# Output and down projections as seven block products, with the sums of blocks on VectorE

### What is the reference?

```python
merged = (jax.nn.sigmoid(ga) * jnp.einsum("bsc,cd->bsd", attn, w_attn_branch[l])
          + jax.nn.sigmoid(gc) * jnp.einsum("bsc,cd->bsd", conv, w_conv_branch[l]))
h = h + jnp.einsum("bsd,de->bse", merged, w_out[l])             # output projection: 512 x 1024 by 1024 x 1024
hn = rms_norm(h, ffn_norm[l])
up = causal_depthwise_conv(jnp.einsum("bsd,df->bsf", hn, w_up[l]), ffn_conv_w[l])   # 2 x 2816 columns
gate, val = jnp.split(up, 2, axis=-1)
h = h + jnp.einsum("bsf,fd->bsd", jax.nn.silu(gate) * val, w_down[l])   # down projection: 512 x 2816 by 2816 x 1024
...
return rms_norm(h, final_norm)
```

### What was edited?

The two products become Winograd's form of Strassen's scheme. The output projection is one group of 4 pairs of inner tiles, the down projection three groups of 8, 8 and 6 feature tiles (4, 4 and 3 pairs), each right behind its own up slots. Within a group tokens, inner tiles (even and odd) and columns are each cut in two, and seven products of 256 tokens x half the inner tiles x 512 columns take the place of eight. Each product has two parts `r` (row tiles of 128 tokens), and each part goes over two weight slots `s`.

Each group has 14 weight slots to split for 8 (6 a column half in the halves of before: 24 in all for the down projection, and now 42). Four of the seven weight operands are sums, formed from `X`, `Y` and `raw` by 8 subtractions (`wino_sums`, k = 0 to 3). For each pair of activation tiles four sums of 128 x 256 are formed (`sums_of`), and four more blocks are split (`summed`). After each part the bank is added to `H` (`wino`): 14 additions a group. The split of the third slot ahead stays the rule, with five rotating buffers.

```diff
 class Tensor
-            def wout(self, c, g, t):
...
-            def down(self, half, c, g, t):
...
+            def wino(self, G, p, r):
+                t, n = WBANKS[p][r], OPERAND[p]
+                W = GW if G else MW
...
+                    self.wait_ge("res", added(G, {3: 0, 4: 2, 5: 3, 6: 5}[p], r))     # p >= 3
+                at = 16 + 2 * FIRST_F[G] if G else 0
+                ts = slice(r * P, (r + 1) * P)
+                for s in range(2):
+                    i = unit(G, p, s)
+                    self.wait_ge("hi", i + 2)
+                    self.wait_ge("lo", i + 2)
+                    for m in range(2 * s, min(2 * s + 2, PAIRS[G])):
+                        self.wait_ge("gl", at + 4 * m + (1, 2, 3, 4, 4, 3, 2)[p])
+                        ws = slice((m % 2) * 512, (m % 2) * 512 + 512)
+                        f = self.mm3(ps[t][:, :], W[:, n, 0, m, ts], W[:, n, 1, m, ts], whi[BUF[i]][:, ws],
+                                     wlo[BUF[i]][:, ws], p < 3 and m == 0, m == PAIRS[G] - 1, True)
...
 class Vector
+            def wino(self, G, p, r):
+                half, c = INTO[p]
+                h = H[:, 2 * half + r, c * 512:c * 512 + 512]
...
+                self.e.tensor_tensor(h, ps[WBANKS[p][r]][:, :], h, ALU.add).then_inc(sems["res"], 1)
+            def sums_of(self, X, parity, at):
+                (a11, a21), (a12, a22) = ((X[:, i, 0, 0:256], X[:, i, 0, 256:512]) for i in range(2))
...
+                if parity == 0:
+                    self.subtract(s3, a11, a21, "ms")
+                else:
+                    self.subtract(s1, a21, a22, "ms", ALU.add)
+                    self.wait_ge("ms", at + 2)
+                    self.subtract(s2, s1, a11, "ms")
+                    self.wait_ge("ms", at + 3)
+                    self.subtract(s4, a12, s2, "ms")
+            def wino_sums(self, G, k):
+                for s in range(2):
+                    w = WIDTH[unit(G, 0, s)]
+                    x, y = XB[G][:, s, 0:w], YB[G][:, s, 0:w]
+                    if k == 0:
+                        self.wait_ge("wx", 16 * G + 16)
+                        self.wait_ge("wy", 16 * G + 16)
+                        self.subtract(y, y, x, "wt")
+                    elif k == 1:
...
+                        self.subtract(y, raw[LOAD_OF[unit(G, 4, s)] % NR][:, 0:w], y, "wt")
+                    elif k == 2:
...
+                        self.subtract(x, y, x, "wt")
+                    else:
...
+                        self.subtract(b, b, y, "wt")
+            def summed(self, X, part, W, m):
+                x, n = X[:, part, 1, :].rearrange("p (a t) -> p a t", a=2), 3 + 2 * part
+                self.e.tensor_tensor(W[:, n:n + 2, 1, m, :], x, W[:, n:n + 2, 0, m, :].bitcast(F),
+                                     ALU.subtract).then_inc(sems["gl"], 1)
...
 def stages(en):
+    def product(G, p, between=None):
+        u = unit(G, p, 0)
+        en.split_all(u + 4)
+        en.wino(G, p, 0)
+        if between:
+            between(0)
+        en.split_all(u + 5)
+        en.wino(G, p, 1)
+        if between:
+            between(1)
+
+    def group(G, sums):
+        en.wino_sums(G, 0)
+        product(G, 0, sums)
+        product(G, 1, lambda part: en.wino_sums(G, 1 if part == 0 else 2))
+        product(G, 2)
+        product(G, 3)
+        en.wino_sums(G, 3)
+
+    def group_normed(G, m, sums):
+        group(G, sums)
+        product(G, 4)
+        en.eps_on(m, 0)
+        en.eps_on(m, 1)
+        en.norm_rest(m, 0)
+        en.norm_rest(m, 1)
+        product(G, 5)
+        en.eps_on(m, 2)
+        en.eps_on(m, 3)
+        u = unit(G, 6, 0)
+        en.split_all(u + 4)
+        en.wino(G, 6, 0)
+        en.turn(m, 0)
+        en.turn(m, 1)
+        en.split_all(u + 5)
+        en.wino(G, 6, 1)
+        en.norm_rest(m, 2)
+        en.norm_rest(m, 3)
```

More of the change, by code:

```diff
@@ L27 @@
 SLOT_WOUT = 42
-SLOT_FFN = 50
-N_HALF = 22 + 12
-SLOT_B2 = SLOT_FFN + 2 * N_HALF
+N_UNITS = 14
+SLOT_FFN = SLOT_WOUT + N_UNITS
+TILES_OF = [0, 8, 8, 6]
+PAIRS = [4, 4, 4, 3]
+FIRST_F = [0, 0, 8, 16]
+UNIT0 = [SLOT_WOUT] + [SLOT_FFN + 2 * (FIRST_F[G] + TILES_OF[G]) + N_UNITS * (G - 1) for G in (1, 2, 3)]
+LAST_G = 3
+SLOT_B2 = UNIT0[LAST_G] + N_UNITS
 B2_HGF, B2_HGQ, B2_HGI = SLOT_B2, SLOT_B2 + 3, SLOT_B2 + 6
@@ L77, with up_slot, unit, added @@
 WIDTH = [1024] * N_SLOTS
-for _hf in range(2):
-    for _c in range(2):
-        WIDTH[SLOT_FFN + _hf * N_HALF + 22 + 6 * _c + 5] = 512
+for _p in range(7):
+    WIDTH[UNIT0[LAST_G] + 2 * _p + 1] = 512
 for _i in range(4):
     WIDTH[B2_HGI + _i] = 804
+UNITS_OF = {UNIT0[G] + 2 * p + s: (G, p, s) for G in range(4) for p in range(7) for s in range(2)}
+B11, B21, B12, B22 = range(4)
+RINGED = {1: B21, 4: B22, 6: B21}
+DRAM = {}
+BLOCK0 = []
+_at = 0
+for _i in range(N_SLOTS):
+    if _i not in UNITS_OF:
+        DRAM[_i] = _at
+        _at += 1
+    elif _i in UNIT0:
+        BLOCK0.append(_at)
+        _at += 8
+N_DRAM = _at
+for _i, (_G, _p, _s) in UNITS_OF.items():
+    if _p in RINGED:
+        DRAM[_i] = BLOCK0[_G] + 2 * RINGED[_p] + _s
+RING = [i for i in range(N_SLOTS) if i in DRAM]
+LOAD_OF = {i: n for n, i in enumerate(RING)}
+OPERAND = [0, 1, 4, 5, 6, 3, 2]
+WBANKS = [(6, 7), (4, 5), (3, 0), (6, 7), (3, 0), (6, 7), (6, 7)]
+INTO = [(0, 0), (0, 0), (1, 1), (0, 1), (0, 1), (1, 1), (1, 0)]
+WRITTEN = [-12, 0, -4, -6, 6, 4, -2]
+def up_slot(f, g):
+    G = 1 + f // 8
+    return UNIT0[G] - 2 * TILES_OF[G] + 2 * (f - FIRST_F[G]) + g
+def unit(G, p, s):
+    return UNIT0[G] + 2 * p + s
+def added(G, p, r):
+    return 14 * G + 2 * p + r + 1
 SEMAPHORES = """
-w0 w1 w2 hi lo used
-x0 x1 x2 x3 wa pp sqx add osm rsc xn ec par g1 fn oh vd po cw srx m m0 m1 m2 m3 x2s y0 ln out
+w0 w1 w2 wx wy wt hi lo used
+x0 x1 x2 x3 wa pp sqx add osm rsc xn ec par fn oh vd po cw srx m m0 m1 m2 m3 x2s yl out
 sq eps rt rs pg nlo nhi tr xh xl tm res
-qev vev qk tt ex t1 cp av sk skx nrm psc ahi alo
-cvc cvp cvy cvt cvz cvh cvl gt bra bm ma mh ml
+qev vev qk tt ex t1 cp av sk skx nrm psc ahi alo ms
+cvc cvp cvy cvt cvz cvh cvl gt bra bm ma
 vem ve lb lbe ua ub sl um gh gl
@@ L121 @@
      ring((0, 1, 2, 6), [(SLOT_Q + i, 0, "rsc", i + 1) for i in range(5)]))
-ring((1, 2, 0), [(SLOT_FFN + hf * N_HALF + 2 * j + g, 0, "ub", 4 * (11 * hf + j) + 2 * g + 2)
-                 for hf in range(2) for j in range(11) for g in range(2)], {0: ("xl", 12)})
+for _G in (1, 2, 3):
+    ring((1, 2, 0), [(up_slot(f, g), 0, "ub", 4 * f + 2 * g + 2)
+                     for f in range(FIRST_F[_G], FIRST_F[_G] + TILES_OF[_G]) for g in range(2)],
+         {0: ("xl", 12)} if _G == 1 else {0: ("res", added(_G - 1, 4, 1))})
 ring((1, 0), [(at + i, 0, name, i + 1) for at, n, name in (
@@ L129 @@
 NORM_BANKS = [(4, 5), (3, 0), (4, 5), (3, 6)]
[L130 to L134, removed]
+NORMED_BY = [None, 0, LAST_G]
+BUF = [i % NR for i in range(SLOT_WOUT)]
+BUF += [n % 5 for n in range(N_UNITS)] + [4, 5, 9]
+BUF += [n % 5 for n in range(SLOT_B2 - 1 - len(BUF))] + [6, 3, 4, 5]
+BUF += [i % NR for i in range(len(BUF), N_SLOTS - 2)] + [7, 8]
 PREV = [max([j for j in range(i) if BUF[j] == BUF[i]], default=-1) for i in range(N_SLOTS)]
 def rows_done(n, t, slot):
-    return ("tm", 3 * n + t + 1) if t < 3 else ("used", slot + 1)
+    return ("tm", 3 * n + t + 1 + (28 if n else 0)) if t < 3 else ("used", slot + 1)
 def probs_free(n):
@@ L182 @@
     begin = warm = first = sums = roots = split = split_all = split_hi = split_lo = norm_rest = turn = part = fm = idle
-    q = k = v = qk = soft = norm = tr = cp = pv = ft = cc = cx = cb = gate = branch = merge = wout = idle
-    distances = biases = ffn = lower = up = glu = down = block2 = idle
+    q = k = v = qk = soft = norm = tr = cp = pv = ft = cc = cx = cb = gate = branch = merge = idle
+    distances = biases = ffn = lower = up = glu = block2 = wino = wino_sums = merge_sums = glu_sums = eps_on = idle
     nq_low = hf = hl = hq = hi = av = src = nk = nq = sq = sk = z = idle
@@ L227, in slot @@
         en.split_all(min(i + 3, N_SLOTS))
[L229 to L234, removed]
+    def product(G, p, between=None):
[29 more added lines that the diff above has]
+        en.turn(m, 0)
         en.turn(m, 1)
-        rows(3)
+        en.split_all(u + 5)
+        en.wino(G, 6, 1)
+        en.norm_rest(m, 2)
         en.norm_rest(m, 3)
-        en.turn(m, 2)
     def first_three(m, i, tile, tiles):
         en.part(i, 0, 0)
+        en.turn(m, 2)
         en.part(i, 1, 0)
@@ L311, in stages @@
             en.gate(n, j)
+            if j == 0 and n and n % 2 == 0:
+                for part in range(2):
+                    en.merge_sums(n // 2 - 1, part)
         slot(SLOT_GATE + 3 * n + 2)
@@ L317, in stages @@
     en.begin_norm(1)
[L318 to L326, removed]
-    en.ffn()
[L329 to L332, removed]
+    group_normed(0, 1, lambda part: en.merge_sums(3, part))
+    en.ffn()
+    for G in (1, 2, 3):
+        last = FIRST_F[G] + TILES_OF[G] - 1
+        for f in range(FIRST_F[G], last + 1):
```

(206 more changed lines are left out.)

198 lines of the change are left out of this document (121 added, 77 removed).

### What did one profiled run look like?

The page is one execution under the profiler, slowest core; times in us unless marked ns, Lnnn a source line. Parts: engine busy times, 40 slices in busy tenths (PEclk is TensorE's granted clock), DMA queues, the critical chain, the costliest instruction groups (busy, mean ns, idle before and its releaser), DMA issues.

```text
span 1050.5 us, 13952 instructions
## 1 busy us (share of the span) xinstructions
PE 1038.4 (99%) x5453; PEld 846.1 (81%) x5453; DVE 593.9 (57%) x1110; ACT 445.9 (42%) x855; POOL 51.0 (5%) x71
## 2 busy tenths in 40 slices
PE   9999999999999999999999999999999999999997
PEld 7877778888888888888888888899888677777785
DVE  6466665445356666533466563553456673567757
ACT  5355542233345434431234442453244454556640
POOL 0000000000001100000000000125200001000000
PEclk9999999999999999999999999999999999999999
DMA  7421133222341842333122323334211222511012
GB/s 277 160 65 57 61 101 100 95 89 98 123 140 41 275 152 87 98 125 110 61 101 85 100 97 110 131 122 135 91 61 61 61 81 71 211 41 41 21 61 80
DMA packets 29106, 107.08 MB, mean 102 GB/s; under 512 B 3227, under 2 KB 3371, under 8 KB 28401
## 3 DMA queue, kind: packets, MB, share of 16 engines
q1 hardware_dynamic: 24864, 86.13, 24.8%
q0 software_dynamic: 4032, 19.96, 5.3%
q10 hardware_dynamic: 144, 0.10, 0.0%
HBM read 101.44 MB, written 7.36 MB: 104 GB/s over the span
## 4 chain that ended last, share of the span: by engine, by line
PE 88%; DVE 5%; ACT 4%; issue 2%; DMA 2%; DVEq 0%; SPq 0%; ACTq 0%
PE ps L780 26%; PE ps L782 25%; PE ps L781 25%; PE ps L1054 2%; PE ps L1222 2%; PE ps L1205 1%; PE ps L1187 1%; DMA raw<-wp 1%; ACT whi L1285 1%; PE ps L1143 1%; PE ps L1106 1%; ACT SC L1336 1%; PE ps L1175 1%; DVE wlo L1633 0%; DVE SC L1739 0%
## 5 line engine op out<-in xcount | busy, mean ns | idle before, releaser
L780 PE MATMUL ps<-XH,whi 128*128 128x512 f32 (+1 forms) x864 | 336.7, 390 | 0.6 <-DVE XL L1646 0.2
L782 PE MATMUL ps<-XH,wlo 128*128 128x512 f32 (+1 forms) x864 | 326.9, 378 | 0.0
L781 PE MATMUL ps<-XL,whi 128*128 128x512 f32 (+1 forms) x864 | 326.5, 378 | 0.0
L1633 DVE TENSOR_TENSOR wlo<-raw,whi 128x1024 fp32r<-128x1024 f32 (+1 forms) x158 | 191.6, 1218 | 166.7 <-ACT whi L1285 166.1
L1285 ACT CAST whi<-raw 128x1024 fp32r<-128x1024 f32 (+1 forms) x158 | 161.2, 1027 | 95.9 <-PE ps L782 70.5
L780 PEld LDWEIGHTS ps<-XH,whi 128*128 128x128 f32 x864 | 162.6, 188 | 43.0 <-issue 12.4
L782 PEld LDWEIGHTS ps<-XH,wlo 128*128 128x128 f32 x864 | 162.6, 188 | 31.2
L781 PEld LDWEIGHTS ps<-XL,whi 128*128 128x128 f32 x864 | 162.8, 188 | 27.8 <-issue 0.5
L780 PE MATMUL ps<-whi,GH 128*128 128x512 f32 x176 | 68.8, 391 | 0.0
L782 PE MATMUL ps<-whi,GL 128*128 128x512 f32 x176 | 68.5, 389 | 0.0
L781 PE MATMUL ps<-wlo,GH 128*128 128x512 f32 x176 | 68.5, 389 | 0.0
(11 more groups left out here) (305 smaller groups left out, 1333.1 us busy)
## 6 DMA issues: line engine op xcount, KB each, us to landing
raw<-wp SPq DMA_DIRECT2D x150, 512.0 KB, 3.5
vec_dram<-row_dram POOLq DMA_DIRECT2D x1, 3072.0 KB, 13.7
H<-x POOLq DMA_DIRECT2D x1, 2048.0 KB, 8.1
x_dram<-H POOLq DMA_DIRECT2D x1, 2048.0 KB, 8.8
A<-w1c POOLq DMA_DIRECT2D x2, 1024.0 KB, 6.3
A<-x_dram POOLq DMA_DIRECT2D x1, 2048.0 KB, 12.8
y<-A SPq DMA_DIRECT2D x8, 256.0 KB, 2.0
raw<-wp SPq DMA_DIRECT2D x4, 402.0 KB, 3.9
```

Source lines behind the costliest of these rows:

```text
L780: self.e.matmul(o, ah, bh, start=start, stop=False)
L781: self.e.matmul(o, ah, bl, start=False, stop=False)
L782: return self.e.matmul(o, al, bh, start=False, stop=stop)
L1633: self.e.tensor_tensor(wlo[BUF[i]][:, 0:w], raw[i % NR][:, 0:w], whi[BUF[i]][:, 0:w].bitcast(F), ALU.subtract).then_inc(sems["lo"], 1)
```

### How fast was the old version?

| | |
|---|---|
| median of 3 runs | 1054.07 us (1054.03 to 1054.26) |
| span of the profiled execution | 1050.5 us |
| PE busy | 1038.4 us, 99% |
| PEld busy | 846.1 us, 81% |
| DVE busy | 593.9 us, 57% |
| ACT busy | 445.9 us, 42% |
| POOL busy | 51.0 us, 5% |
| PE's granted clock in 40 slices | 9 tenths or more in each |
| HBM read | 101.44 MB |
| chain of work that ended last | PE 88%, DVE 5%, ACT 4%, issue 2%, DMA 2% |

### What happened to the run time?

New time over old: 1.0205, so slower.

The changed kernel takes 1075.12 us (median of 4 runs, 1073.48 to 1077.14) against 1054.05 us: 1.0205 times as long, with a 95% interval of 1.0188 to 1.0221. The profiled execution took 1076.44 us, with a span of 1074.6 us; that of before had 1050.5 us.

The account below looks back on a forecast made before the run. The prediction took TensorE to bound the kernel before, with VectorE's added work stalling it inside the products. Stalls of about 30 us against 20.3 us saved gave about 10 us slower: 1064 us, range 1050 to 1074 us.

Parts of the forecast that it names:

- The saving: Output and down projections: 90 matmuls fewer (24 and 66) at 0.225 us, 20.3 us saved, all on the path.
- The full down groups: Fourth product's second slot ready about 24 us after the up slots, TensorE ready at 17.6: about 6 us lost in each.
- Output projection and last group: The norm's 1.2 us VectorE operations sit ahead of splits and bank-freeing additions: estimated losses of 8 and 10 us.
- The sum: All groups together: stalls of about 30 us against 20.3 us saved, a net of about 10 us slower.
- The way to the other side: VectorE enters each group with splits further ahead; stalls about 10 us, time near 1044 us; chance of faster 0.14.

### Why the prediction missed

**The measured outcome.** The kernel became 21.1 us slower (1075.1 for 1054.1 us) because the work that the block products add to VectorE stands in one order inside the products, and TensorE waits for it longer than it saves: its larger waits in the changed kernel come to 28.8 us, where it had waited for 0.8 us. With the weight subtractions on 32 of 1024 columns alone the kernel took 1061.5 us. With ScalarE's squares moved behind its weight casts alone it took 1068.1 us. With both it took 1055.3 us, the time before the change within the interval (ratio 0.9997 to 1.0020). Even there the 20 us saved on TensorE do not show. The largest loss that is left lies in the last group: it took 42.0 us in the profiled execution, where without any waits it would take an estimated 31.4 us (the two down projections of before, 122.6 us, less 66 matmuls, 15.0 us, and less the 76.2 us of the two full groups' matmuls). With the additions to `H` on 32 of 512 columns alone the kernel took 1064.0 us, but they were not tried together with the other two. The extra splits and the norm's place in VectorE's order were not tried, so what the rest is due to stays open.

**The saving: right.** The prediction took 90 matmuls at 0.225 us, 20.3 us, off the path. The trace has 90 matmuls fewer at 0.227 us, 20.4 us, and the 41 up slots that lie whole between the products take 223.2 us in both kernels.

**The full down groups: right.** The prediction said that the fourth product's second slot would be ready 24 us behind the up slots, where TensorE could use it at 17.6 us, and that this costs 6 us in each of the two. The operations that it counted up to that slot, 12 of 1.2 us and 6 of 0.69 us, are those of the trace, and the slot started 22.7 us into the first group and 24.0 us into the second, where 13 matmuls at the low clock lay ahead of it. Their 168 matmuls are 38.1 us and the groups took 43.2 and 44.4 us, so 5.1 and 6.3 us were lost. Most of the wait showed earlier, 3.2 us at the second product, but the later point binds. Putting the first pair of subtractions behind the splits cut that wait to 0.9 us, yet the fourth product's second slot again started 22.7 us into the group, and the kernel took 1079.9 us. With the weight subtractions on 32 columns that slot started 19.1 us into the group, and the two groups took 39.5 us each.

**Output projection and last group: the failed step.** The prediction estimated losses of 8 and 10 us there. The output projection took 51.2 us for 47.5 less 24 matmuls, 42.1 us, and the stage behind its norm lost 2.9 us more: 12.0 us. The three down groups took 135.2 us for 122.6 less 66 matmuls, 107.6 us. Less the 5.1 and 6.3 us of the full groups, and with 2.9 us in the stage behind, the last group lost 19.0 us. Here the prediction counted VectorE's own operations and its norm, and left out what VectorE waits for. In these two groups ScalarE squares each part of `H` that VectorE has just added, and its cast of the next weights stands behind that square. VectorE then stands idle for 1.7 us ahead of a split, twice in each group. With the squares behind the casts the kernel took 7.1 us less at unchanged work; that is 7.1 of the 13.0 us by which the two estimates fell short (31.0 for 18 us). The last group also has only 18 matmuls a product (4.1 us, against 24 and 5.4 us), so less of VectorE's work is hidden; that part of the rest is read from the trace and was not tried.

**The sum.** The losses of the four groups and the stages behind the norms are 12.0, 5.1, 6.3 and 19.0 us, with 2.1 us elsewhere 44.5 us; less 20.4 us this is the 24.1 us between the two profiled spans (1074.6 and 1050.5). The medians lie only 21.1 us apart, which makes the losses 41.5 us: the profiled execution of after was longer than its median (1076.4 for 1075.1 us) and that of before shorter. Span and time of one execution differ by 1.8 us (1074.6 and 1076.4), so of the 3.6 us between the span and the median time of before about half is a fast execution. The prediction had 30 us of losses, and its range ended at 1074 us.

**The clock: not in the prediction, and at most a small part of the miss.** Behind the five longest waits 41 matmuls stepped by 0.43 us, the 1.2 GHz level, which is 8 us more than at 0.227 us. With TensorE kept busy through these waits none did so, and the kernel still took 1075.3 us: TensorE came earlier to points that VectorE sets. Only the second full group of the profiled execution shows a cost: with 13 slow steps it took 44.4 us, without them 43.2 us. That 1.2 us is less than the spread of the changed kernel's own times (1073.5 to 1077.1 us).

**The way to the other side** was that VectorE enters the groups with splits further ahead. It did not: only the two weight slots of the first product were split when a group began.

**The price of an operation and the order of a queue.** The Trainium skill, page "VectorE: DVE Perf Modes", section "The TRN2 errata — SBUF-src ops pay a fixed extra latency per instruction", gives an fp32 `tensor_tensor` addition as (N+151)/0.96 ns; worked out from it, an estimate for 1024, 512 and 256 elements is 1224, 691 and 424 ns. This case's trace of the kernel after agrees, for additions and subtractions: by group of like operations the means are 1214 to 1229, 680 to 693 and 425 ns, though single splits took 1.48 us. The page "PSUM — Partial Sum Buffer" of the Trainium skill, section "Engine vs sequencer instructions", says that the queues of ScalarE and VectorE are strict FIFO. The trace agrees: a cast whose data were ready stood behind a square, and VectorE lost 1.7 us at it.

### What carries over to other kernels?

When work moves from a saturated engine to one that is half idle on average, add up the second engine's work in the stage where it lands, in its own order, up to the first operand that the saturated engine needs: here it was 22.7 us of VectorE against 17.6 us of TensorE in a stage where VectorE had been busy for 40% of the time before the change. Then look for pairs of engines that wait for each other in turn. A square that waits for an addition, ahead of a cast that the next split waits for, cost 7.1 us with no work of its own on the path. To see whether a visible wait, or a fallen clock behind it, is the cost, ask which later point it delays: with the wait cut from 3.2 to 0.9 us that point stayed where it was and the kernel took 4.7 us more, and with the clock held up the kernel took the same time.

### What did the runs show of the hardware?

In the changed kernel the clock granted to TensorE fell behind each wait of 3.2 us and more in the four groups, but not for the same number of matmuls: two waits of 3.18 us each were followed by 6 and by 13 steps at 0.43 us. Its waits of 1.4 and 1.6 us were followed by none. Other runs show that the length of a wait alone does not tell: with the additions on 32 columns one wait of 3.18 us was followed by no slow step, and one of 2.0 us was. A stream of 128 x 128 matmuls into an unused bank held the granted clock at 1.00 in all four groups, in the place of waits of 1.6 to 6.1 us. The six slow steps in the first full group, ahead of a point that VectorE sets, cost nothing (43.18 us with them, 43.20 us without); in the run with the first subtractions behind the splits, 7 such steps right behind that point made one full group 44.8 us long, where the other, without them, took 43.2 us.
